# The last four down units computed piece by piece, with two quarter pieces at the end, and a reordered final norm

## The edit

The last four down units (blocks 18 to 21) are now done piece by piece. There are five pieces: both halves of tile 0, the first half of tile 1, and the second half of tile 1 as two quarters of 256 columns. The quarters start in banks of their own (6 and 7), which hold only the sum over the last four blocks; `final_base` adds the sum over blocks 0 to 17 from the old bank to the residual before any piece is finished. Squares are scaled inside ScalarE's instruction, and the mean is one `tensor_scalar`; for the last piece it stands ahead of the weighting on VectorE. ScalarE scales tile 0 between the squares of tile 1, and issues the last store itself.

```diff
-LAST_PAIR = (FC - 2, FC - 1)
+LAST = (FC - 4, FC - 3, FC - 2, FC - 1)
+PIECES = ((0, 0, HALF), (0, HALF, D), (1, 0, HALF), (1, HALF, HALF + 2 * P), (1, HALF + 2 * P, D))
...
-        def h_squares(act, turn, t, half):
-            n = 2 * OWN * turn + 2 * t + half
-            act.wait_ge(fin_added if turn else h_ready, 2 * t + half + 1)
+        def h_squares(act, t, half):
...
-        def down_unit(pe, f, t, halves=(0, 1)):
+        def piece_bank(a, b, t):
+            if b - a < HALF:
+                return bank[:, B_LAST + a % HALF // (b - a), 0:b - a]
+            return bank[:, B_OUT + 2 * (a // HALF) + t, :]
+
+        def down_part(pe, f, t, a, b):
+            hi, lo = unit_ready(pe, ("D", f), 0)
+            pe.wait_ge(act_lo, 2 + f - WIDE_F + 1)
+            m = slice((f % SLOTS_A) * OWN * P + t * P, (f % SLOTS_A) * OWN * P + (t + 1) * P)
+            o, own = piece_bank(a, b, t), b - a < HALF
+            return three_pass(o, a_hi[:, m], a_lo[:, m], hi[:, a:b], lo[:, a:b], own and f == LAST[0], f == FC - 1)
+
+        def down_unit(pe, f, t):
             hi, lo = unit_ready(pe, ("D", f), 0)
             pe.wait_ge(act_lo, 2 if f < WIDE_F else 2 + f - WIDE_F + 1)
             if f == 0:
                 pe.wait_ge(h_ready, 2 * t + 2)
             m = slice((f % SLOTS_A) * OWN * P + t * P, (f % SLOTS_A) * OWN * P + (t + 1) * P)
-            for half in halves:
+            for half in range(2):
                 w_ = slice(half * HALF, (half + 1) * HALF)
                 ins = three_pass(bank[:, B_OUT + 2 * half + t, :], a_hi[:, m], a_lo[:, m], hi[:, w_], lo[:, w_],
-                                 f == 0, f == FC - 1)
+                                 f == 0, f == LAST[0] - 1 and (t, half) == (OWN - 1, 1))
             return ins
 
-        def final_add(dve, t, half):
-            dve.wait_ge(down_done, 2 * t + half + 1)
-            h = x_own[:, t, half * HALF:(half + 1) * HALF]
-            nc.vector.tensor_tensor(h, bank[:, B_OUT + 2 * half + t, :], h, ALU.add).then_inc(fin_added, 1)
-
-        def final_weight(dve, t, half):
-
-            c = slice(half * HALF, (half + 1) * HALF)
-            if t == 0 and half == 0:
+        def final_base(dve):
+
+            h = x_own[:, 1, HALF:D]
+            dve.wait_ge(*released[(("D", LAST[0] - 1), 0)])
+            nc.vector.tensor_tensor(h, bank[:, B_OUT + 3, :], h, ALU.add).then_inc(fin_base, 1)
+
+        def final_add(dve, n):
+            t, a, b = PIECES[n]
+            dve.wait_ge(down_done, n + 1)
+            if b - a < HALF:
+                dve.wait_ge(fin_base, 1)
+            h = x_own[:, t, a:b]
+            nc.vector.tensor_tensor(h, piece_bank(a, b, t), h, ALU.add).then_inc(fin_added, 1)
+
+        def final_squares(act, n):
+            t, a, b = PIECES[n]
+            act.wait_ge(fin_added, n + 1)
+            act.wait_ge(ss3_ready if n else ss2_ready, n or 2 * OWN)
+            nc.scalar.activation(junk[:, 0:b - a], x_own[:, t, a:b], ACT.Square, scale=D ** -0.5,
+                                 accum_out=ss3[:, n:n + 1]).then_inc(ss3_ready, 1)
+
+        def final_mean(dve, n):
+            a = PIECES[n][1]
+            dve.wait_ge(ss3_ready, n + 1)
+            if a > 0:
+                dve.wait_ge(ms3_ready, n)
+            nc.vector.tensor_scalar(ms3[:, n:n + 1], ss3[:, n:n + 1], ms3[:, n - 1:n] if a > 0 else EPS, None,
+                                    ALU.add).then_inc(ms3_ready, 1)
+
+        def final_rstd(pool, t):
+            n = max(i for i, piece in enumerate(PIECES) if piece[0] == t)
+            pool.wait_ge(ms3_ready, n + 1)
+            nc.gpsimd.tensor_tensor(rs2[:, 1, t:t + 1], ms3[:, n:n + 1], neg_half[:, 0:1], ALU.pow).then_inc(rs2_ready, 1)
+
+        def final_weight(dve, n):
+
+            t, a, b = PIECES[n]
+            if n == 0:
...
-            dve.wait_ge(fin_added, 2 * t + half + 1)
-            nc.vector.tensor_tensor(hs[:, t, c], x_own[:, t, c], fwb[:, c], ALU.mult).then_inc(fin_weighted, 1)
+            dve.wait_ge(fin_added, n + 1)
+            nc.vector.tensor_tensor(hs[:, t, a:b], x_own[:, t, a:b], fwb[:, a:b], ALU.mult).then_inc(fin_weighted, 1)
 
         def final_scale(eng, t, half):
 
             c = slice(half * HALF, (half + 1) * HALF)
-            eng.wait_ge(fin_weighted, 2 * t + half + 1)
+            last = max(i for i, (u, a, _) in enumerate(PIECES) if u == t and a // HALF == half)
+            eng.wait_ge(fin_weighted, last + 1)
             eng.wait_ge(rs2_ready, OWN + t + 1)
             if half:
-                eng.wait_ge(ss2_ready, 2 * OWN + 2 * t + 2)
+                eng.wait_ge(ss3_ready, last + 1)
...
-                for t in range(OWN):
-                    for half in range(2):
-                        c = slice(half * HALF, (half + 1) * HALF)
-                        sp.wait_ge(fin_ready[half], t + 1)
-                        sp.dma_start(out[t][:, c], x_own[:, t, c]).then_inc(stored, 16)
+                for t, half in ((0, 0), (0, 1), (1, 0)):
+                    c = slice(half * HALF, (half + 1) * HALF)
+                    sp.wait_ge(fin_ready[half], t + 1)
+                    sp.dma_start(out[t][:, c], x_own[:, t, c]).then_inc(stored, 16)
                 sp.wait_ge(stored, 16 * 2 * OWN)
...
-                for f in range(FC - LAG, FC - 2):
+                for f in range(FC - LAG, FC - len(LAST)):
                     for t in range(OWN):
                         ins = down_unit(pe, f, t)
                     ins.then_inc(unit_used, 1)
-                for t in range(OWN):
-                    for half in range(2):
-                        for f in LAST_PAIR:
-                            ins = down_unit(pe, f, t, (half,))
-                        ins.then_inc(down_done, 1)
+                for t, a, b in PIECES:
+                    for f in LAST:
+                        ins = down_part(pe, f, t, a, b)
+                    ins.then_inc(down_done, 1)
...
-                for t in range(OWN):
-                    for half in range(2):
-                        h_squares(act, 1, t, half)
-                for t in range(OWN):
-                    final_scale(act, t, 1)
+                for n in range(3):
+                    final_squares(act, n)
+                final_scale(act, 0, 1)
+                for n in range(3, len(PIECES)):
+                    final_squares(act, n)
+                final_scale(act, 1, 1)
+                act.wait_ge(fin_ready[1], OWN)
+                act.dma_start(out[1][:, HALF:D], x_own[:, 1, HALF:D]).then_inc(stored, 16)
...
-                for turn in range(2):
-                    for t in range(OWN):
-                        h_rstd(pool, turn, t)
+                for t in range(OWN):
+                    h_rstd(pool, t)
+                for t in range(OWN):
+                    final_rstd(pool, t)
...
@@ -1975,16 +2023,21 @@
                         gate_add(dve, f)
                         if f == WIDE_F:
                             hidden_lo(dve)
-                for half in range(2):
-                    final_add(dve, 0, half)
-                    final_weight(dve, 0, half)
-                    h_mean(dve, 1, 0, half)
-                for half in range(2):
-                    final_add(dve, 1, half)
+                final_base(dve)
+                for n in range(2):
+                    final_add(dve, n)
+                    final_weight(dve, n)
+                    final_mean(dve, n)
+                final_add(dve, 2)
                 final_scale(dve, 0, 0)
-                for half in range(2):
-                    final_weight(dve, 1, half)
-                    h_mean(dve, 1, 1, half)
+                final_weight(dve, 2)
+                final_mean(dve, 2)
+                final_add(dve, 3)
+                final_weight(dve, 3)
+                final_mean(dve, 3)
+                final_add(dve, 4)
+                final_mean(dve, 4)
+                final_weight(dve, 4)
                 final_scale(dve, 1, 0)
```

More of the change, by code:

```diff
@@ L194, in build @@
         rden = alloc("rden", [P, 2, 4])
-        ss2 = alloc("ss2", [P, 2, OWN, 2])
-        ms2 = alloc("ms2", [P, 2, OWN, 2])
+        ss2 = alloc("ss2", [P, OWN, 2])
+        ms2 = alloc("ms2", [P, OWN, 2])
+        ss3, ms3 = ss[:, 0:len(PIECES)], ms[:, 0:len(PIECES)]
         rs2 = alloc("rs2", [P, 2, OWN])
@@ L222, in build @@
         B_TURN = (6, 7, 4, 5)
+        B_LAST = 6
         n1_in, c_in, n2_in, fw_in = sem("n1_in"), sem("c_in"), sem("n2_in"), sem("fw_in")
@@ L267, in build @@
         ss2_ready, ms2_ready, rs2_ready = sem("ss2_ready"), sem("ms2_ready"), sem("rs2_ready")
+        ss3_ready, ms3_ready, fin_base = sem("ss3_ready"), sem("ms3_ready"), sem("fin_base")
         hs_ready, ht_ready, n2_hi_ready, n2_lo_ready = sem("hs_ready"), sem("ht_ready"), sem("n2_hi_ready"), sem("n2_lo_ready")
@@ L1165, in residual @@
             nc.vector.tensor_tensor(h, bank[:, B_OUT + 2 * half + t, :], h, ALU.add).then_inc(h_ready, 1)
-        def h_squares(act, turn, t, half):
```

(34 more changed lines are left out.)

## The computation

```python
def rms_norm(x, w):
    xf = x.astype(jnp.float32)
    y = xf * lax.rsqrt(jnp.mean(xf * xf, axis=-1, keepdims=True) + RMS_EPS)
    return (y * w.astype(jnp.float32)).astype(x.dtype)
...
        h = h + mix
        hn2 = rms_norm(h, norm2_w[l])
        h = h + (jax.nn.silu(hn2 @ w_gate[l]) * (hn2 @ w_up[l])) @ w_down[l]

    return rms_norm(h[:, META_PAD + N_META:], final_norm_w)
```

## Baseline

| what | us |
|---|---|
| three runs | 403.27, 405.55, 420.24 (median 405.55) |
| the profiled execution, its own time | 404.84 |
| its span on the slowest core (core 6) | 402.7 |
| spans of the eight cores | 399.5 to 402.7 |
| PE busy | 390.3 (97% of the span) |
| VectorE, ScalarE busy | 271.3, 236.7 |
| GpSimd busy | 29.9 |
| a store of 256 KB, from issue to landing (median of 4) | 2.1 |
| mean granted TensorE clock, core 6 | 0.991 |

### Profiler output for the unedited kernel

The page is one execution under the profiler, slowest core; times in us unless marked ns, Lnnn a source line. Parts: engine busy times, 40 slices in busy tenths (PEclk is TensorE's granted clock), DMA queues, the critical chain, the costliest instruction groups (busy, mean ns, idle before and its releaser), DMA issues.

```text
span 402.7 us, 6061 instructions; the slowest of 8 cores (399.5 to 402.7 us)
## 1 busy us (share of the span) xinstructions
PE 390.3 (97%) x2229; PEld 332.0 (82%) x2229; DVE 271.3 (67%) x444; ACT 236.7 (59%) x422; POOL 29.9 (7%) x50
## 2 busy tenths in 40 slices
PE   5999899999999999999999999999999999999993
PEld 1889888898899888898888888888888888888882
DVE  1763799888889756768867576655656556565525
ACT  3764788788878745847456546445554455544503
POOL 0000111131222200200200000000000000000001
PEclk9899999999999999999999999999999999999998
DMA  7989574395673056526735863666566765664002
GB/s 188 310 213 267 192 264 154 127 283 166 208 209 107 2 149 219 157 89 176 237 98 184 266 201 114 219 209 196 159 176 203 199 201 163 182 204 136 0 2 104
DMA packets 21772, 69.78 MB, mean 173 GB/s; under 512 B 2800, under 2 KB 4080, under 8 KB 21744
## 3 DMA queue, kind: packets, MB, share of 16 engines
q1 hardware_dynamic: 21024, 68.35, 55.4%
q10 hardware_dynamic: 720, 1.05, 1.1%
HBM read 68.35 MB, written 1.05 MB: 172 GB/s over the span
## 4 chain that ended last, share of the span: by engine, by line
PE 83%; DMA 6%; DVE 4%; SPq 3%; issue 2%; ACT 1%; POOL 1%; POOLq 0%; DVEq 0%; ACTq 0%
PE bank L358 17%; PE bank L359 17%; PE bank L360 17%; PE bank L1294 17%; PE bank L1295 8%; DMA x_own<-in_x 3%; DMA stage<-in_w 3%; PE bank L699 1%; SPq L476 1%; PE bank L707 1%; SPq L1422 1%; SPq L343 1%; SPq L418 1%; PE bank L594 1%; PE bank L872 1%
## 5 line engine op out<-in xcount | busy, mean ns | idle before, releaser
L335 DVE TENSOR_TENSOR w_lo<-stage,w_hi 128x1024 fp32r<-128x1024 f32 x48 | 58.6, 1222 | 27.1 <-ACT w_hi L326 26.8
L326 ACT ACTIVATE w_hi<-stage 128x1024 fp32r<-128x1024 f32 x48 | 49.8, 1052 | 23.9 <-PE bank L1295 14.6
L1294 PE MATMUL bank<-xo,w_hi 128*128 128x512 f32 x144 | 51.3, 398 | 0.0
L1294 PE MATMUL bank<-xo,wkg_hi 128*128 128x512 f32 x144 | 51.1, 397 | 0.0
L335 DVE TENSOR_TENSOR wkg_lo<-stage,wkg_hi 128x1024 fp32r<-128x1024 f32 x26 | 32.8, 1263 | 26.2 <-ACT wkg_hi L326 26.2
L358 PE MATMUL bank<-w_hi,xo 128*128 128x512 f32 (+1 forms) x96 | 38.0, 396 | 2.6 <-DVE w_lo L353 2.6
L1295 PE MATMUL bank<-xo,w_lo 128*128 128x256 f32 x144 | 40.4, 281 | 0.0
L1295 PE MATMUL bank<-xo,wkg_lo 128*128 128x256 f32 x144 | 40.4, 281 | 0.0
L326 ACT ACTIVATE wkg_hi<-stage 128x1024 fp32r<-128x1024 f32 x26 | 27.4, 1053 | 17.9 <-PE bank L1295 13.7
L359 PE MATMUL bank<-w_lo,xo 128*128 128x512 f32 (+1 forms) x96 | 37.1, 387 | 0.0
L360 PE MATMUL bank<-w_hi,xo 128*128 128x512 f32 (+1 forms) x96 | 37.1, 386 | 0.0
(11 more groups left out here) (233 smaller groups left out, 857.8 us busy)
## 6 DMA issues: line engine op xcount, KB each, us to landing
stage<-in_w SPq DMA_DIRECT2D x86, 512.0 KB, 4.4
xt_in<-in_xt SPq DMA_DIRECT2D x14, 512.0 KB, 4.6
stage<-in_x SPq DMA_DIRECT2D x9, 512.0 KB, 5.3
x_in<-in_x SPq DMA_DIRECT2D x7, 512.0 KB, 5.9
stage<-in_w ACTq DMA_DIRECT2D x4, 256.0 KB, 8.4
stage<-in_w SPq DMA_DIRECT2D x4, 256.0 KB, 9.6
x_own<-in_x SPq DMA_DIRECT2D x2, 512.0 KB, 10.5
out<-x_own SPq DMA_DIRECT2D x4, 256.0 KB, 2.1
```

The source lines that it names most:

```text
L326: ins = nc.scalar.activation(hi, stage[STAGE_OF[n]][:, c], ACT.Copy)
L335: ins = nc.vector.tensor_tensor(lo, stage[STAGE_OF[n]][:, c], hi.bitcast(F32), ALU.subtract)
L1294: nc.tensor.matmul(bank[:, b, :], hi[:, c], xo[:, :, 0:OWN, c], start=k == 0, stop=False)
```

## A guess before measuring

PE was taken to bound the kernel up to 395.7 us, leaving only the tail to shorten; 0.8 + 0.2 + 0.1 less 0.1 on PE gave 1.0 us off a middle of 404.5, so 403.5 us, range 401.6 to 405.9.

## Timing with the edit

Change in run time: +3.6%.

The first comparison gave 418.96 us for the changed kernel (median of 6 executions, 418.65 to 420.62) and 412.19 us for the kernel before (6 executions, 403.27 to 420.24); the recorded ratio is 1.0357, interval 1.0318 to 1.0395. This ratio can't be read without one fact: in each of the six executions of the changed kernel two or four cores had a mean granted TensorE clock of 0.92 to 0.93, and three of the six before took about as long (418.82, 419.82 and 420.24 us; their clocks are not on record), so the ratio sets executions with such cores against executions without.

The account below looks back on a forecast made before the run.

Parts of the forecast that it names:

- slower by over 2%: Whole kernel: chance 0.02; strongest way was a late store from ScalarE's queue, yet 409.8 us would still be within 2%.
- PE bounds the kernel and its work stays the same but for 0.1 us: Up to 395.7 us of 402.7: PE bounds, matmul work stays; twice the matmuls at half the columns add 0.1 us.
- the last four units' weights: Ahead of the tail: needed earlier, but splits end at 383.9, before the need near 387, so no wait.
- The mean ahead of the weighting: Tail, VectorE: the mean started at 398.01 behind a weighting of 0.68 us; putting it first takes 0.8 us off.
- The quarters: Tail, last pieces: add and squares shrink about 0.25 us each, most is lost again, 0.1 us left.
- 0.4 us late for the last addition: After the third piece: about 2.7 us of VectorE work beside 2.7 us of matmuls; last add some 0.4 us after PE.
- The store from ScalarE's queue: End of the tail: the last store starts 0.2 us after its data, behind another's issue; ScalarE's queue saves that.
- the feared late landing: Last store from ScalarE's queue, unused since the start, lands 6 us later: 409.8 us, still within 2%.

## Looking back

### Why the prediction was wrong

**The main cause of the measured 418.96 us.** In all six executions of the first comparison two or four cores had a mean granted TensorE clock of 0.92 to 0.93. In the profiled one it was 0.81 on two cores from about 13 to 174 us, and they ended 16 us behind the others: 416.7 and 415.0 us against 398.3 to 401.7 us on the six cores at full clock. The time of an execution is that of its slowest core. The same happens to the unchanged kernel, which took 418.82, 419.82 and 420.24 us in three of its six executions of that comparison, and on another chip, with low clocks on record, 419.62 us or more in all of 11. On the chip where it was rarer it hit 8 of 48 executions of the unchanged kernel and 2 of 12 of the changed one. There the changed kernel took 403.52 us in the median, against 404.45 us (ratio 0.9983, interval 0.9963 to 1.0002, so a gain just short of clear). The long executions of the first comparison can be compared too: 418.96 us changed against a middle of 419.82 us unchanged, again 0.9 us less. So the ratio of 1.0357 measures the clock of the executions that met, and no run showed a slowdown by the change.

**The step that failed.** The forecast took as its starting point the executions of the kernel before at 403.3 to 405.6 us, took 1.0 us off, and gave 403.5 us with a range of 401.6 to 405.9. One of the three times known then was 420.24 us. It was left out of both the range and the chances, though the measured time is a median over executions that can all fall that way; the chance of slower by over 2% was put at 0.02. Three times with one at 420 us did not support that.

**PE bounds the kernel and its work stays the same but for 0.1 us.** Right where the clock is 1.00: the tail shortened and the core spans shortened by about as much (the median of cores at full clock fell from 400.2 to 398.95 us). On core 6 of the changed kernel the matmuls of the last 12 us start without a gap, so PE did not wait for the last four units' weights. The 24 quarter matmuls start 0.12 us apart, 2.9 us for what took 12 x 0.23 = 2.7 us before, so the term was about 0.15 us.

**The mean ahead of the weighting, put at 0.8 us.** The largest term of the sum, and mis-sized. In the kernel before, with only this order changed, it was worth nothing: 404.76 us against 404.45 (interval of the ratio 0.9983 to 1.0025), with a tail of 7.1 to 7.6 us as before. The mean did start 0.4 us earlier, but GpSimd's power then ran beside a weighting of 128x512 on VectorE and took 0.93 us instead of 0.55. With the weighting held back the power took 0.55 us again, at the same early start, which shows the cause. In the full change too the order was worth less than nothing: with the last weighting put back ahead of the mean, the power took 0.55 us and the last scale started 0.1 us earlier (2.24 us after the start of the last matmul instead of 2.35). Without the quarters but with the rest of the change, the mean started 0.8 us earlier as reckoned, and the last scale only 0.35 us earlier; that remainder belongs to the rearranged work on VectorE and ScalarE, which was not taken apart further.

**The quarters, put at 0.1 us.** Mis-sized the other way; they carry most of the gain. The start of the last scale moved from 3.20 us after the start of the last matmul without them to 2.35 with them, 0.85 us. Of this 0.58 us is the earlier mean (1.90 to 1.32) and 0.27 us the shorter weighting that the power has to wait out (0.93 to 0.66 us). About 0.1 us of the 0.58 is only that the last matmul is half as wide; the rest comes from the shorter last addition and squares. So from the start of the last addition the quarters are worth 0.74 us (2.78 to 2.04). The forecast had cut their worth to 0.1 us because it let VectorE be 0.4 us late for the last addition. That did not follow from its own terms, 2.7 us of VectorE work beside 2.7 us of matmuls: a bank's addition starts 0.3 to 0.4 us after the start of its last matmul at either end of that stretch. In the trace VectorE takes 2.87 us from the third piece's addition to the last one, PE 2.98 us between the last matmuls of these two pieces, and the last addition is not late.

**The store from ScalarE's queue, put at 0.2 us.** The step to the issue was right: the store is issued 0.03 us after its data instead of 0.2 us, and the feared late landing did not come (2.5 to 2.8 us from issue to landing). But nothing of it is seen at the end of the span. From the start of ScalarE's last scale to the end it was 3.80 us in the mean of 24 cores with the store on SyncE's queue (3.59 to 4.13), and 3.81 us in the mean of 32 cores with it on ScalarE's (3.61 to 4.25). No run changed the store alone, so where the 0.2 us went stays open.

**The sum.** From the start of the last addition to the start of the last scale it was 3.13 us before, 2.78 without the quarters and 2.04 with the full change, so 0.35 + 0.74 = 1.09 us, less about 0.15 us on PE: 0.9 us, beside 0.9 us measured in the median on a chip where most executions keep the full clock. That the forecast's 1.0 us lies near this is luck: the order was put at 0.8 us and gave nothing, the store at 0.2 us and gave nothing that is seen, and the quarters with the rearranged work gave what was missing.

**What stays open.** What decides whether a pair of cores falls to 0.81 in an execution. In the first comparison six of six changed executions had it, and three of six unchanged ones by their times. If the nine fell at random on twelve executions, all six changed ones would be hit about 1 time in 11, so chance is enough but not proved. The chip of that comparison is not on record, so it is not known whether a later run repeats it.

### What to carry to other kernels

When some executions of the kernel before stand 4% or more above the rest, look at span and granted clock of every core first, compare only like with like, and give that level its share of the forecast; an end of the kernel worth 1 us can't be seen through it. In a tail, cut the last piece smaller rather than only reorder it. Before a small GpSimd instruction is put on the path, see what VectorE runs beside it: a weighting with both inputs in SBUF made it wait until 0.4 us after its own end.

### What the runs showed of the hardware

The granted clock fell to 0.81 mostly by pairs of cores, also across both dies: in one execution of the changed kernel cores 2 to 5 had a mean of 0.92 while 0, 1, 6 and 7 had 0.994 to 0.998. In the profiled one it fell at about 13 us and came back at about 174 us with PE busy at that time. Neither the length nor the cost is fixed. On one chip an execution of the unchanged kernel had four cores at a mean of 0.81 to 0.83 and took 451.87 us; on another a core of a kernel close to the changed one had 0.81 in spells of some 15 us, early and again from 197 to 388 us. The share of executions differed more between chips than between the kernels on one chip: for the unchanged kernel 8 of 48 on one and all 11 on another.

A power of 128x1 on GpSimd took 0.55 us alone and beside an addition of 128x512 on VectorE with one input in a bank, 0.66 us beside a weighting of 128x256 and 0.93 us beside one of 128x512, both with their inputs in SBUF.
